# Gates of three token blocks by one-hot products instead of two by products and one by scattered cells

**Profile.** The page is one execution under the profiler, slowest core; times in us unless marked ns, Lnnn a source line. Parts: engine busy times, 40 slices in busy tenths (PEclk is TensorE's granted clock), DMA queues, the critical chain, the costliest instruction groups (busy, mean ns, idle before and its releaser), DMA issues.

```text
span 1577.8 us, 20953 instructions
## 1 busy us (share of the span) xinstructions
PE 1504.6 (95%) x7484; PEld 1316.3 (83%) x7484; DVE 1227.2 (78%) x2144; ACT 768.1 (49%) x1427; POOL 686.7 (44%) x400
## 2 busy tenths in 40 slices
PE   7999989999998999999897899999999999999996
PEld 5877747799998999999897788888888887787885
DVE  7569986588999867876654678878888778887976
ACT  3559990323224468777663344444444444443442
POOL 4843343564668777878873222222222221221200
PEclk9999999999999999999999899999999999999998
DMA  7527210333334868989999899989999889999971
GB/s 273 169 89 253 100 44 0 131 117 127 114 91 140 280 191 240 258 243 274 265 282 391 335 364 329 363 331 357 341 331 360 334 329 384 371 367 380 372 271 71
DMA packets 150983, 396.98 MB, mean 252 GB/s; under 512 B 29409, under 2 KB 70753, under 8 KB 134497
## 3 DMA queue, kind: packets, MB, share of 16 engines
q1 hardware_dynamic: 79168, 242.38, 42.0%
q0 software_dynamic: 36864, 134.30, 26.2%
q10 hardware_dynamic: 34848, 18.97, 4.2%
HBM read 349.40 MB, written 46.20 MB: 251 GB/s over the span
## 4 chain that ended last, share of the span: by engine, by line
PE 55%; POOL 16%; DVE 12%; DMA 7%; issue 6%; ACT 3%; ACTq 1%; DVEq 0%; POOLq 0%
PE bank L1807 26%; PE bank L989 15%; POOL gate_matrix L281 13%; PE bank L821 6%; PE bank L1440 5%; DMA gate_rows_then_feed<-in_peer_rows 4%; DMA gate_matrix<-gate_values,gate_cells 3%; POOL gathered L1153 2%; PE bank L876 2%; DVE xc L718 1%; PE bank L1428 1%; ACT v_hi L1847 1%; POOL rms L521 1%; DVE hit_late L1072 1%; DVE v_lo L1895 1%
## 5 line engine op out<-in xcount | busy, mean ns | idle before, releaser
L1153 POOL DMA_INDIRECT gathered<-in_peer_rows,expert_rows x128 | 191.1, 1493 | 516.5 <-DVE gather_sum L1191 507.3
L989 PE MATMUL bank<-xhi,ut_hi 128*128 128x384 f32 x1024 | 351.4, 343 | 16.6 <-DVE ut_lo L1023 10.1
L989 PE MATMUL bank<-xhi,ut_lo 128*128 128x384 f32 x1024 | 345.6, 338 | 0.0
L989 PE MATMUL bank<-xlo,ut_hi 128*128 128x384 f32 x1024 | 344.9, 337 | 0.0
L281 POOL DMA_INDIRECT gate_matrix<-gate_values,gate_cells x128 | 246.3, 1924 | 67.7 <-issue 35.0
L1807 PE MATMUL bank<-v_hi,w_hi 128*128 128x512 f32 x760 | 236.4, 392 | 12.8 <-DVE w_lo L1911 12.8
L1847 ACT ACTIVATE v_hi<-gate_rows_then_feed 128x1024 fp32r<-128x1024 f32 x128 | 135.7, 1061 | 225.3 <-PE bank L1807 193.8
L1807 PE MATMUL bank<-v_lo,w_hi 128*128 128x512 f32 x760 | 235.4, 391 | 0.0
L1807 PE MATMUL bank<-v_hi,w_lo 128*128 128x512 f32 x760 | 234.9, 390 | 0.0
L989 PEld LDWEIGHTS bank<-xhi,ut_hi 128*128 128x128 f32 x1024 | 194.5, 190 | 22.1 <-DVE ut_lo L1023 11.0
L989 PEld LDWEIGHTS bank<-xlo,ut_hi 128*128 128x128 f32 x1024 | 194.4, 190 | 1.8
(11 more groups left out here) (250 smaller groups left out, 2382.6 us busy)
## 6 DMA issues: line engine op xcount, KB each, us to landing
u_raw<-in_peer_u_turned SPq DMA_DIRECT2D x128, 512.0 KB
gate_rows_then_feed<-in_peer_rows SPq DMA_DIRECT2D x128, 512.0 KB, 7.2
gate_rows_then_feed<-gate_matrix SPq DMA_DIRECT2D x64, 384.0 KB
activations<-gel SPq DMA_DIRECT2D x48, 384.0 KB
acts_in<-activations SPq DMA_DIRECT2D x48, 384.0 KB
u_raw<-in_w_in_chunks SPq DMA_DIRECT2D x28, 512.0 KB, 4.2
gate_matrix<-stage ACTq DMA_DIRECT2D x24, 384.0 KB
gate_matrix<-gate_zeros SPq DMA_DIRECT2D x8, 1024.0 KB, 7.9
```

The costliest lines, as they stand in the source:

```text
L989: ins = self.nc.tensor.matmul(self.bank[b + r % 2][:, 0:DTOK], u[r % 2][:, k, :], x[:, k, 0:DTOK], start=(i == 0), stop=(i == 3 * KD - 1))
L1153: self.nc.gpsimd.indirect_dma_start(out=self.tile[q % RING][:, :], out_offset=None, in_=self.table, in_offset=bass.IndirectOffsetOnAxis(ap ...
```

**Starting point.**

| | before |
|---|---|
| median of 3 runs | 1573.59 us |
| the profiled execution | 1579.84 us, span 1577.8 us |
| PE busy | 1504.6 us (95%) |
| DVE busy | 1227.2 us (78%) |
| ACT busy | 768.1 us (49%) |
| POOL busy | 686.7 us (44%) |
| scatters on POOL (L281), 128 | 246.3 us, mean 1924 ns |
| gathers on POOL (L1153), 128 | 191.1 us, mean 1493 ns |

**Reference program.**

```python
q = x @ w_q                                   # 8 heads, two halves of 128 each
s1, s2 = q[:, :, 0] @ k1.T, q[:, :, 1] @ k2.T # 128 scores each
v1, i1 = top_k(s1, 16);  v2, i2 = top_k(s2, 16)
top_s, pos = top_k(v1[:, None] + v2[None, :], 16)   # of 256 sums
idx = (i1 * 128 + i2) at pos                  # 16 of 16384 experts, for each head and token
g = softmax(top_s)
act = gelu(x . u_tab[idx])                    # per token, 8 * 16 experts
y = sum(g * act * v_tab[idx])
h = layer_norm(ALPHA * h + y)
```

**Modification.** Block 2 gets its gates by one-hot products too (96 groups in place of 64, over 52 steps in place of 46), so the scatters, the zeroing of the matrix and the lists of cells go. GpSimd makes the lower halves in all steps of the stage. VectorE scales the one-hots instead of ScalarE. The gathers of block 3 begin in the stage `queries`, from the rows of the first four heads.

```diff
-SELECT_AT = {ST: (0, 0, 0, 0, 1, 1, 1, 1), DT: (2, 2, 3, 3, 4, 4, 5, 5), 0: tuple(range(7, 15)),
-             1: tuple(range(28, 36))}
-TURN_AT = {15: 0, 36: 1}
-HOT_AT, HOT_STEPS = 16, 46
+SELECT_AT = {0: (0, 0, 1, 1, 2, 2, 3, 3), DT: (10, 10, 11, 11, 12, 12, 13, 13), 1: tuple(range(14, 22)),
+             2: tuple(range(28, 36))}
+TURN_AT = {9: 0, 23: 1, 37: 2}
+HOT_AT, HOT_STEPS = 10, 52
...
 def far_ops(m):
     s = m - BY_QUERIES
-    if s < FIRST_GATHER + 2 or 28 <= s < 36:
+    if m < QC - 3 or QC < m and s < HOT_AT + 1:
         return 0
-    return 1 - s % 2 if 9 < s < 15 else 1
+    if m <= QC:
+        return 1 if m == QC - 3 else 2
+    return 1 - s % 2 if 14 <= s < 22 or 28 <= s < 36 else 1
...
 # queries, ScalarE (and the same for m in QC to BY_QUERIES)
+            for q in range(weighed_by(n - 1) if n else 0, weighed_by(n)):
+                far.weigh(eng, q)
             acts.gelu_to_store(eng, n, n, n // GELS)
...
 # queries, VectorE
         for n in range(QC):
             q, side = n // 2, n % 2
+            for e in range(FAR_BY[n], FAR_BY[n + 1]):
+                far.use(eng, e)
...
+        for e in range(FAR_BY[QC], FAR_BY[QC + 1]):
+            far.use(eng, e)
...
 # gates
-    LOW_PARTS, HIGH_PARTS = 4, 6
+    LOW_PARTS, HIGH_PARTS = 4, 4
-    ALL_GROUPS = GROUPS * ST
+    ALL_GROUPS = GROUPS * DT
...
 # gates, VectorE, one_hots
+                eng.wait_ge(hot_ready, n + 1)
+                V.tensor_tensor(out=hot[:, u, 0, :, :], in0=hot[:, u, 0, :, :],
+                                in1=selT[:, b, 2, t:t + NT].unsqueeze(2).broadcast_to([P, NT, KEYS]),
+                                op=ALU.mult).then_inc(hot_scaled, 1)
...
-                if s >= BY_POOL:
-                    acts.lower_by_vector(eng, m + 1, m + 1)
...
 # gates, GpSimd
-                if s < BY_POOL:
-                    acts.lower(eng, m + 1, m + 1)
+                acts.lower(eng, m + 1, m + 1)
                 for q in range(started_by(s - 1), started_by(s)):
                     far.start(eng, q)
-                for k in range(SCATTERED_BY[m], SCATTERED_BY[m + 1]):
-                    cells.scatter(eng, k)
...
 # gates, ScalarE
-                for n in groups_in(s):
-                    b, t, u = n // GROUPS, n % GROUPS * NT, n % 2
-                    eng.wait_ge(hot_ready, n + 1)
-                    for i in range(NT):
-                        ins = S.activation(hot[:, u, 0, i, :], hot[:, u, 0, i, :], ACT.Copy,
-                                           scale=selT[:, b, 2, t + i:t + i + 1])
-                    ins.then_inc(hot_scaled, 1)
```

More of the change, by code:

```diff
@@ L61 @@
 GELS = 4
-ST = DT - 1
 NT, HALF = 4, P // 2
@@ L66 @@
 HALF_GROUPS = GROUPS // 2
-BY_POOL = 7
-SELECT_AT = {ST: (0, 0, 0, 0, 1, 1, 1, 1), DT: (2, 2, 3, 3, 4, 4, 5, 5), 0: tuple(range(7, 15)),
-             1: tuple(range(28, 36))}
-TURN_AT = {15: 0, 36: 1}
-HOT_AT, HOT_STEPS = 16, 46
-FIRST_GATHER = 6
+SELECT_AT = {0: (0, 0, 1, 1, 2, 2, 3, 3), DT: (10, 10, 11, 11, 12, 12, 13, 13), 1: tuple(range(14, 22)),
+             2: tuple(range(28, 36))}
+TURN_AT = {9: 0, 23: 1, 37: 2}
+HOT_AT, HOT_STEPS = 10, 52
 def far_ops(m):
     s = m - BY_QUERIES
-    if s < FIRST_GATHER + 2 or 28 <= s < 36:
+    if m < QC - 3 or QC < m and s < HOT_AT + 1:
         return 0
-    return 1 - s % 2 if 9 < s < 15 else 1
[L83 to L90, removed]
+    if m <= QC:
+        return 1 if m == QC - 3 else 2
+    return 1 - s % 2 if 14 <= s < 22 or 28 <= s < 36 else 1
 FAR_BY = [sum(far_ops(e) for e in range(m)) for m in range(MADE + 1)]
@@ L132, in build @@
         pB = sb("pB", [P, PC_END])
-        cells = GateCells(nc, sem, sb, gates_dram)
         xhi = sb("xhi", [P, KD, T], F32R)
@@ L137, in build @@
         with ExitStack() as st:
-            mixed = mixer(nc, a, sem, st, bank, h, ident, ones, iota, small, pB, cells, acts)
+            mixed = mixer(nc, a, sem, st, bank, h, ident, ones, iota, small, pB, acts)
         acts.hold_gelus(sb)
@@ L148, in build @@
             key = rb("key", [P, TB, QH, 2, TOPK], U32)
-            cells.hold(rb)
             with ExitStack() as st:
[L151 to L154, removed]
+                asked = queries(nc, a, sem, st, bank, h, ident, iota, pB, xhi, xlo, acts, far, act_dram, top, pos, key,
+                                mixed, feed_room, feed_parts)
+            made = gates(nc, sem, bank, ident, iota, acts, far, act_dram, top, pos, key, gates_dram, shared, feed, asked)
         with ExitStack() as st:
-                used = experts(nc, a, sem, st, bank, h, small, acts, far, act_dram, feed, cells, made, out)
+                used = experts(nc, a, sem, st, bank, h, small, acts, far, act_dram, feed, made, out)
                 with nc.Block() as block:
@@ L206 @@
     inverted: Callable | None = None
[L209 to L288, removed]
@@ L329, in in_one_place, with mixer @@
     return whole, sb(f"{name}_parts", shape, F32R)
-def mixer(nc, a, sem, st, bank, h, ident, ones, iota, small, pB, cells, acts):
+def mixer(nc, a, sem, st, bank, h, ident, ones, iota, small, pB, acts):
     V, S, G = nc.vector, nc.scalar, nc.gpsimd
@@ L436, in sync @@
                     eng.dma_start(ln[:, i, :], a[name].partition_broadcast(P)).then_inc(ln_loaded, 16)
[L437 to L440, removed]
             for c in rows_with(n):
@@ L451, in gpsimd @@
                allow_small_or_imprecise_dtypes=True)
-        G.memset(cells.zeros[:, :], 0.0)
-        cells.number_tokens(eng)
         G.memset(small[:, 0:1], -0.5)
@@ L1099, in softmax, with list_rows @@
                                in1=self.total[:, 0:n].unsqueeze(2).broadcast_to([P, n, TOPK]), op=ALU.mult)
-    def list_rows(self, link, far):
-        link(self.nc.vector.scalar_tensor_tensor(out=far.rows[:, :], in0=self.sel[:, 0, :], scalar=float(KEYS),
-                                                 in1=self.sel[:, 1, :], op0=ALU.mult, op1=ALU.add))
+    def list_rows(self, link, far, q, n):
+        link(self.nc.vector.scalar_tensor_tensor(
+            out=far.rows[:, q * TOPK:(q + n) * TOPK], in0=self.sel[:, 0, 0:n * TOPK], scalar=float(KEYS),
+            in1=self.sel[:, 1, 0:n * TOPK], op0=ALU.mult, op1=ALU.add))
         self.nc.vector.sem_inc(far.listed, 1)
@@ L1148, in start @@
     def start(self, eng, q):
-        if q == 0:
-            eng.wait_ge(self.listed, 1)
+        if q in (0, EARLY_HEADS * TOPK):
+            eng.wait_ge(self.listed, 1 + q // (EARLY_HEADS * TOPK))
         after(eng, self.added, q - RING + 1)
@@ L1284, in load_first, with queries @@
             self.load_g(eng, 3)
-def queries(nc, a, sem, st, bank, h, ident, iota, pB, xhi, xlo, acts, act_dram, top, pos, key, mixed, cells,
+def queries(nc, a, sem, st, bank, h, ident, iota, pB, xhi, xlo, acts, far, act_dram, top, pos, key, mixed,
             room, room_parts):
@@ L1307, in queries @@
     PICK_AT = 2 * EARLY_HEADS - 1
+    started_by = lambda n: 0 if n < QC - 4 else far.started(FAR_BY[n])
+    weighed_by = lambda n: far.products(FAR_BY[n])
+    assert PICK_AT + 5 <= QC - 4
     ln = sb("ln1", [P, 2, D])
@@ L1369, in scalar @@
             acts.upper(eng, m + 1, m + 1, (m + 1) // UB + 1)
+            for q in range(weighed_by(m - 1), weighed_by(m)):
+                far.weigh(eng, q)
             acts.gelu_to_store(eng, m, m, m // GELS)
@@ L1396, in gpsimd @@
                 link(G.tensor_tensor(out=blk, in0=blk, in1=ln[:, 1, :], op=ALU.add))
-            for k in range(SCATTERED_BY[n], SCATTERED_BY[n + 1]):
-                cells.scatter(eng, k)
+            for q in range(started_by(n - 1), started_by(n)):
+                far.start(eng, q)
         for m in range(QC - 1, BY_QUERIES + 1):
             acts.lower(eng, m, m)
-            if QC <= m < BY_QUERIES:
-                for k in range(SCATTERED_BY[m], SCATTERED_BY[m + 1]):
-                    cells.scatter(eng, k)
+            if m <= BY_QUERIES:
+                for q in range(started_by(m - 1) if m >= QC else started_by(m), started_by(m)):
+                    far.start(eng, q)
     def tensor(eng):
@@ L1492, in vector @@
             if n == PICK_AT:
-                cells.place_tokens(eng, link)
-                picks.places(link, ST, 0, EARLY_HEADS)
+                picks.places(link, DT, 0, EARLY_HEADS)
                 picks.match(link, 0, EARLY_HEADS)
@@ L1500, in vector @@
             elif n == PICK_AT + 2:
-                link(picks.softmax(eng, link, 1, EARLY_HEADS, cells.gate[:, 0:EARLY_HEADS * TOPK]))
-                cells.list_cells(eng, link, picks.sel, 0, EARLY_HEADS)
+                link(picks.softmax(eng, link, 1, EARLY_HEADS, far.gate[:, 0:EARLY_HEADS * TOPK]))
+                picks.list_rows(link, far, 0, EARLY_HEADS)
+        for e in range(FAR_BY[QC], FAR_BY[QC + 1]):
+            far.use(eng, e)
     def released(eng):
@@ L1512, in queries, with gates @@
     return Programs(sync, tensor, scalar, vector, gpsimd, released)
```

(35 more changed lines are left out.)

**Predicted.** The prediction took TensorE to bound the gate stage, with the scatters on GpSimd off the path. It summed 26 + 7 + 5 + 3 - 17 - 4 - 4 = +16 us to 1590 us, between 1570 and 1612 us.

**After the run.** New time over old: 1.0551, so slower.

The changed kernel takes 1664.09 us (median of 4 runs, 1658.14 to 1666.76) against 1575.57 us before: slower, by a ratio of 1.0551 (95% interval 1.0520 to 1.0583), or 89 us. The profiled execution took 1666.76 us, span 1665.0 us.

What follows compares the result with a forecast made beforehand.

Steps and rivals of the forecast that it cites:

- some 3 us more: In the two selections VectorE has over 6 us of work in some steps, adding some 3 us.
- 9.7 us of TensorE's waits given back: Gate stage: TensorE's waits behind the one-hots go, as ScalarE's scaling goes and gathers no longer queue behind scatters: 9.7 us.
- 32 more groups add 26 us to TensorE: Gate stage, on TensorE's path: 32 more groups of four tokens at 0.81 us each add 26 us.
- about 17 us of its waits go: Gate stage: of TensorE's 25 us of waits behind one-hots, GpSimd's lower halves and VectorE, about 17 us come back.
- 25 steps without groups lose 7 us: Gate stage: upper half, lower half and gelu in sequence last about a bare product; some 0.3 us lost each, 7 us.
- The early gathers cost about 5 us: End of query stage: seven added VectorE operations of about 1.2 us make ScalarE wait before a gelu, about 5 us.
- Three fewer gathers give back 4 us in the last stage: Last stage, where DMA is full: three fewer gathers left there give back about 4 us.
- The clock would give back 4 us: The clock that fell after TensorE's old waits gives back another 4 us.

**Why the prediction missed.**

The forecast was 1590 us, 16 us slower, with a range to 1612 us; measured were 1664 us, 89 us slower. The side was right, the size far off: about 67 of the 89 us come from a loss for which the sum had 3 us.

The main cause is that GpSimd's subtractions hold VectorE while VectorE, given the scaling as well, has no time to spare. Each lower half takes GpSimd 2.4 us, and the VectorE instruction with two inputs that begins under it stands still until GpSimd is done: the compare of 1.22 us takes up to 3.45 us. In 280 us of the stage VectorE stood still for 84 us, 2.1 us per lower half, more than the 1.22 us that the same subtraction costs on VectorE itself. With the scaling added VectorE became the engine that sets the step: 7.28 us instead of 5.93 us when both moves (lower halves to GpSimd, scaling to VectorE) are undone, over 53 steps 71 us. With the lower halves back on VectorE, which is more work for it, the kernel was 49 us faster (1615.6 us); with half of GpSimd's subtraction left out and VectorE's work unchanged it was 55 us faster (1609.4 us); with the scaling back on ScalarE, where single compares were still held to 3.425 us, 57 us (1606.8 us); with both moves undone 67 us (1596.7 us). So it takes both, the hold and the added load: either move undone alone brings most of the time back.

The step that failed is the load of VectorE. In this stage the prediction saw VectorE as loaded only in the two selections, with "over 6 us of work in some steps" and "some 3 us more". It priced the lower halves' move to GpSimd only by the latency of upper half, lower half and gelu in sequence, and the scaling's move to VectorE not at all: it counted it as 9.7 us of TensorE's waits given back. It never asked what the work on GpSimd does to VectorE, and it had no term for an instruction that stands still. The price of that was 67 us where 3 us were written, and in place of the 9.7 us given back TensorE waited 49.9 us for VectorE's scalings.

The Trainium skill has the rule: "SBUF — State Buffer", section "Who interferes with whom", says that a DVE instruction with two SBUF inputs contends with a GpSimd instruction that reads SBUF, and that the later one blocks for the whole of the other. The trace agrees: 3.44 us against 1.22 us for one and the same compare.

It could be read in the trace of before, in the first steps of the gate stage, where GpSimd made the lower halves there too. VectorE's timeline of the kernel before has the same match twice, of the same shape, the second under a GpSimd lower half that ran from 480.43 us (its own row follows):

```profile
475.51 1.23 DVE L1072 TENSOR_TENSOR hit_late<-placef_late,iotab_late 128x1024 bf16<-128x1024 bf16 x1
...
480.81 3.66 DVE L1072 TENSOR_TENSOR hit_late<-placef_late,iotab_late 128x1024 bf16<-128x1024 bf16 x1
```

```profile
480.43 2.96 POOL L1016 TENSOR_TENSOR ut_lo<-u_raw,ut_hi 128x1024 fp32r<-128x1024 f32 x1
```

1.23 us against 3.66 us: minimum and maximum of one shape, side by side, show the hold.

The other steps, one by one:

- 32 more groups add 26 us to TensorE, and about 17 us of its waits go, 9.7 us of them with ScalarE's scaling. Without the two moves this came out about right: with the scatters replaced by products and everything else undone, the waits of the stage fell by 15 us and the kernel was 4 us slower than before (1582.3 us, ratio 1.0036, 95% interval 1.0017 to 1.0056). In the changed kernel it did not: TensorE's waits behind one-hots and lower halves between 466 and 910 us rose from 25.3 to 57.5 us, 48.3 us of them behind VectorE's scalings.
- 25 steps without groups lose 7 us, since upper and lower half in sequence are as long as a product. No such loss against VectorE's lower halves appeared: the 14 steps from product 81 to 95 took 64.1 us with GpSimd's lower halves and 65.1 us with VectorE's. The length of GpSimd's subtraction does count a little: with half of it left out they took 62.0 us.
- The early gathers cost about 5 us, because ScalarE waits for VectorE before a gelu. The direction was right, the size too small and the path another: 12 us with them alone undone, 14 us with them undone beside the other two moves. ScalarE did wait, once for 7.7 us, but TensorE's waits there, 3.3 and 8.3 us, were for GpSimd's lower halves, which stood in the queue after gathers that waited 12.95 and 9.36 us for their tiles.
- Three fewer gathers give back 4 us in the last stage. The profile shows 10 us less from product 127 to the end (280.7 against 290.7 us), but little of it is the gathers': with the gathers' number of before and all else as changed it took 283.4 us, and with the other two moves undone 282.7 us with that number and 282.8 us with three fewer. So the gathers explain between nothing and 3 us; what the rest is stays open.
- The clock would give back 4 us. It fell instead: the granted clock was 0.91 between 560 and 640 us, with TensorE waiting in between, against 0.98 before.

**What to carry to other kernels.**

Work moved from VectorE to GpSimd is free for VectorE only where the two do not meet: here a subtraction that runs 2.4 us on GpSimd took 2.1 us from a full VectorE, which does the same subtraction in 1.22 us. Ahead of such a move, look in the trace for one VectorE instruction with its minimum and maximum at one shape, where GpSimd is busy beside it and where it isn't. And a queue that takes its instructions in order should not carry a gather that waits for a buffer ahead of work that the critical engine needs.

**What the runs showed of the hardware.**

- The hold lasts until GpSimd's instruction ends, it is not a sharing: with GpSimd's 2.4 us subtraction a compare reaches 3.45 us, with one over half the columns 2.32 us, and a scaling of 0.69 us that began under a lower half ended 0.54 us after it.
- It works the other way too: GpSimd's lower half took between 2.35 and 3.45 us in the changed kernel, the long ones where VectorE's instruction with two inputs had begun first.
- Of the instructions with one input, the searches for the places of the best eight were spared: all 64 that search a 128x128 tile in SBUF took 283 to 290 ns, 14 of them begun under a lower half. Two of eight reductions met a lower half, which began after them: they took 2.29 us and the lower halves 2.40 and 2.38 us, so neither was held. Two others were held: a cast of 16 columns, 0.17 us elsewhere, took 2.33 us under a lower half, and a shift, 0.22 us elsewhere, took 5.27 us in the line below (VectorE's timeline), while GpSimd issued a gather and then made two lower halves that ended at 488.69 us. The Trainium skill, "SBUF — State Buffer", section "Who interferes with whom", says that such scalar operations can run in a mode that uses the shared ports; the row of the shift agrees, and no run was made on it.

```profile
483.51 5.27 DVE L957 TENSOR_SCALAR place_late<-pos 128x128 uint32<-128x128 uint32 x1
```

- Busy time of VectorE includes its standing still: 84 of 273.8 us between 640 and 920 us.
